# A gated linear unit projected block by block, with the two context blocks first

### What is the reference?

```python
def _conv_mixers(h, w_in, sc_w, cf_b_in, cf_dw_w, cf_dw_b, cf_ln_g, cf_ln_b, w_out, b_out):
    u = h @ w_in                                          # h: normed and modulated x, width 1024
    gate_b, gate_c, xa = u[..., :512], u[..., 512:1024], u[..., 1024:1536]
    ub = u[..., 1536:] + cf_b_in
    ya = gate_b * _depthwise_conv(gate_c * xa, sc_w)      # 3 taps
    z = ub[..., :512] * jax.nn.sigmoid(ub[..., 512:])     # the gated unit
    z = _depthwise_conv(z, cf_dw_w) + cf_dw_b             # 31 taps
    z = jax.nn.silu(_layernorm(z, cf_ln_g, cf_ln_b))
    return jnp.concatenate([ya, z], axis=-1) @ w_out + b_out

# per layer, context and latent tokens apart:
#   h = modulate(rmsnorm(x), shift, scale);  x = x + gate * rmsnorm(mixer(h))
#   h = modulate(rmsnorm(x), shift, scale);  x = x + gate * rmsnorm(swiglu(h))
# layer 0: mixer = _conv_mixers; layer 1: mixer = attention. shift, scale, gate = silu(c) @ ada_w + ada_b
```

### What was edited?

All four groups of a block are projected right after the block's norm, with four weight tiles, four padded buffers and eight (then four) modulation weight tiles placed over space that is still free. Only then do the taps of the four groups follow, with two sets of diagonals in turn; sixteen modulation chunks ride on the taps, one per tick. The first two sets of diagonals are written by VectorE after the first and the second block. The order of blocks in the first norms, the convolutions and the layer norm is context first. The host's arrangement of x and y keeps its old order.

```diff
@@ -21,15 +21,15 @@
 ARENA1 = 229344
 
 
-PADS31 = [15 + 512 * i for i in range(4)] + [2078, 2349]
-PADS3 = [1 + 512 * i for i in range(4)] + [2050, 2307]
+PADS31 = [2078, 2349] + [15 + 512 * i for i in range(4)]
+PADS3 = [2050, 2307] + [1 + 512 * i for i in range(4)]
 FFN_GROUPS = [[(0, 0, 512, 0), (512, 512, 512, 0), (2048, 1024, 256, 1)],
               [(1024, 0, 512, 0), (1536, 512, 512, 0), (2304, 1024, 256, 1)]]
...
-CONV_BLOCKS = LAT_BLOCKS + CTX_BLOCKS
+CONV_BLOCKS = CTX_BLOCKS + LAT_BLOCKS
 SWAP16 = [(i + 16) % 32 for i in range(32)]
...
@@ -269,12 +269,17 @@
 
     o = F0
     cat0 = sb("cat0", [128, 8, NT], BF16, at=o); o += 8 * NT * 2
-
-    awb0 = [sb("awb%d" % i, [128, 8, 256], BF16, at=F0 + i * 4096) for i in range(5)]
-    wout0 = sb("wout0", [128, 8, D], BF16, at=o); o += 16384
-    zpad = sb("zpad", [128, 2624], BF16, at=o)
+    wout0 = sb("wout0", [128, 8, D], BF16, at=o)
+
+    awb0 = [sb("awb%d" % i, [128, 8, 256], BF16, at=(o if i < 4 else F0 + 20480 - 16384) + i * 4096) for i in range(8)]
+    o += 16384
+
+    zpad = [sb("zpad%d" % i, [128, 2624], BF16, at=F0 + (i - 1) * 5248 if i else o) for i in range(4)]
     ppad = sb("ppad", [128, 2624], BF16, at=o); o += 5248
-    dg = sb("dg", [128, 34, 128], BF16, at=o); o += 34 * 256
+
+    dg = sb("dg", [128, 31, 128], BF16, at=o); o += 34 * 256
+    dgo = sb("dgo", [128, 31, 128], BF16, at=S0)
+    cw1 = [sb("cw1_%d" % i, [128, 8, 256], BF16, at=o + i * 4096 if i < 3 else NSW0) for i in range(4)]
     wst = [sb("wst%d" % i, [128, 8, 384], BF16, at=o + i * 6144) for i in range(2)]; o += 2 * 6144
 
 
...
@@ -559,9 +568,10 @@
 
         def ada(l, ng):
 
-            w, ld = (awb0[ng % 5], aw_ld[ng % 5]) if l == 0 else (awb1[ng % 4], aw1_ld[ng % 4])
-            b = ba.take(("ada", l, ng), mod_ok, (l, ng, 1))
-            for u in ba.free:
+            w, ld = (awb0[ada_slot(ng)], aw_ld[ada_slot(ng)]) if l == 0 else (awb1[ng % 4], aw1_ld[ng % 4])
+            bank = ba if l else bn
+            b = bank.take(("ada", l, ng), mod_ok, (l, ng, 1))
+            for u in bank.free:
                 pe.wait_ge(*u[0].at(u[1]))
             pe.wait_ge(*ld.at(ng))
             for j in range(2):
@@ -650,34 +660,34 @@
             side.push(norm(no), gap(no))
 
         last = len(CONV_BLOCKS) - 1
-        for ci in range(4):
-            pe.wait_ge(*wst_ld[ci % 2].at(ci))
-            for bi, (gt, grp, lt, n, v) in enumerate(CONV_BLOCKS):
-                if ci == 0:
-                    side.drain(bi + 1)
-                    pe.wait_ge(*nh.at((h_key(0, 0, gt), 7)))
+        for bi, (gt, grp, lt, n, v) in enumerate(CONV_BLOCKS):
+            side.drain(bi + 1)
+            pe.wait_ge(*nh.at((h_key(0, 0, gt), 7)))
+            for ci in range(4):
+                if bi == 0:
+                    pe.wait_ge(*cw1_ld[ci].at(0))
                 for half, who in ((0, "a"), (1, "s")):
                     b = bk.take((who, ci, bi), zg, (ci, bi))
                     for u in bk.free:
                         pe.wait_ge(*u[0].at(u[1]))
                     for kc in range(8):
-                        i = pe.matmul(ps[b][:, :n], wst[ci % 2][:, kc, half * 128:(half + 1) * 128],
+                        i = pe.matmul(ps[b][:, :n], cw1[ci][:, kc, half * 128:(half + 1) * 128],
                                       HB[grp][:, kc, lt:lt + n], start=(kc == 0), stop=(kc == 7))
                     i.then_inc(*cin.inc((who, ci, bi)))
-                if ci:
                     side.tick()
-            if ci == 0:
-                for ng in range(8, 24):
-                    side.push(ada(0, ng), 2, 1)
+        for ng in range(8, 24):
+            side.push(ada(0, ng), 1, 1)
+        for ci in range(4):
             pe.wait_ge(*dgs.at(("dw", ci)))
             for bi, (gt, grp, lt, n, v) in enumerate(CONV_BLOCKS):
-                pe.wait_ge(*zg.at((ci, min(bi + 1, last))))
+                pe.wait_ge(*zg.at((ci, last)))
                 b = bk.take(("dw", ci, bi), dwv, (ci, bi))
                 for u in bk.free:
                     pe.wait_ge(*u[0].at(u[1]))
                 p0 = PADS31[bi] - 15
                 for j in range(31):
-                    i = pe.matmul(ps[b][:, :n], dg[:, j, :], zpad[:, p0 + j:p0 + j + n], start=(j == 0), stop=(j == 30))
+                    i = pe.matmul(ps[b][:, :n], (dg, dgo)[ci % 2][:, j, :], zpad[ci][:, p0 + j:p0 + j + n],
+                                  start=(j == 0), stop=(j == 30))
                 i.then_inc(*dwm.inc((ci, bi)))
                 side.tick()
         side.drain()
...
@@ -1080,21 +1090,19 @@
             side.push(norm(no), gap(no))
 
         last = len(CONV_BLOCKS) - 1
+        for bi, (gt, grp, lt, n, v) in enumerate(CONV_BLOCKS):
+            side.drain(bi + 1)
+            for ci in range(4):
+                side.tick()
+                if bi:
+                    act.wait_ge(*zg.at((ci, bi - 1)))
+                act.wait_ge(*cin.at(("s", ci, bi)))
+                act.activation(tmpf[ci][:, :n], ps[bk.of[("s", ci, bi)]][:, :n], AF.Sigmoid, bias=cv("cfbin", 4 + ci), scale=1.0
+                               ).then_inc(*cact.inc(("s", ci, bi)))
+                side.tick()
+        for ng in range(8, 24):
+            side.push(idle(2), 1, 1)
         for ci in range(4):
-            for bi, (gt, grp, lt, n, v) in enumerate(CONV_BLOCKS):
-                if ci == 0:
-                    side.drain(bi + 1)
-                k = ci * 6 + bi
-                if k >= 4:
-                    act.wait_ge(*zg.at(((k - 4) // 6, (k - 4) % 6)))
-                act.wait_ge(*cin.at(("s", ci, bi)))
-                act.activation(tmpf[k % 4][:, :n], ps[bk.of[("s", ci, bi)]][:, :n], AF.Sigmoid, bias=cv("cfbin", 4 + ci), scale=1.0
-                               ).then_inc(*cact.inc(("s", ci, bi)))
-                if ci:
-                    side.tick()
-            if ci == 0:
-                for ng in range(8, 24):
-                    side.push(idle(2), 2, 1)
             for bi, (gt, grp, lt, n, v) in enumerate(CONV_BLOCKS):
                 act.wait_ge(*dwm.at((ci, bi)))
                 act.activation(cat0[:, 4 + ci, gt:gt + n], ps[bk.of[("dw", ci, bi)]][:, :n], AF.Identity, bias=cv("dwb", ci), scale=1.0
...
         dve.wait_ge(*c_ld.at("all"))
+        dve.wait_ge(*const_ok.at("all"))
+
+        def taps(ci):
+            for j in range(31):
+                dve.tensor_scalar((dg, dgo)[ci % 2][:, j, :], ident_b[:], cv("dww", j * 4 + ci), None, ALU.mult
+                                  ).then_inc(*dgs.inc(("dw", ci)))
+
         for ng in range(8):
             side.push(ada(0, ng), 2, 1)
...
         last = len(CONV_BLOCKS) - 1
+        for bi, (gt, grp, lt, n, v) in enumerate(CONV_BLOCKS):
+            side.drain(bi + 1)
+            for ci in range(4):
+                side.tick()
+                dve.wait_ge(*cact.at(("s", ci, bi)))
+                dve.scalar_tensor_tensor(zpad[ci][:, PADS31[bi]:PADS31[bi] + n], ps[bk.of[("a", ci, bi)]][:, :n], cv("cfbin", ci),
+                                         tmpf[ci][:, :n], ALU.add, ALU.mult).then_inc(*zg.inc((ci, bi)))
+                side.tick()
+            if bi == 0:
+                taps(0)
+            elif bi == 1:
+                taps(1)
+        for ng in range(8, 24):
+            side.push(ada(0, ng), 1, 1)
         for ci in range(4):
-            if ci:
-                dve.wait_ge(*dwm.at((ci - 1, last)))
-            for j in range(31):
-                dve.tensor_scalar(dg[:, j, :], ident_b[:], cv("dww", j * 4 + ci), None, ALU.mult).then_inc(*dgs.inc(("dw", ci)))
-            for bi, (gt, grp, lt, n, v) in enumerate(CONV_BLOCKS):
-                if ci == 0:
-                    side.drain(bi + 1)
-                k = ci * 6 + bi
-                dve.wait_ge(*cact.at(("s", ci, bi)))
-                dve.scalar_tensor_tensor(zpad[:, PADS31[bi]:PADS31[bi] + n], ps[bk.of[("a", ci, bi)]][:, :n], cv("cfbin", ci),
-                                         tmpf[k % 4][:, :n], ALU.add, ALU.mult).then_inc(*zg.inc((ci, bi)))
-                if ci:
-                    side.tick()
-            if ci == 0:
-                for ng in range(8, 24):
-                    side.push(ada(0, ng), 2, 1)
             for bi in range(last + 1):
                 side.tick()
+
+            if ci < 3:
+                dve.wait_ge(*dwm.at((ci, last)))
+            if ci < 2:
+                taps(ci + 2)
+            elif ci == 2:
...
         def ada0(ng):
-            if ng >= 5:
-                pool.wait_ge(*ada_mm.at((0, ng - 5)))
-            pool.dma_start(out=awb0[ng % 5][:], in_=ada_w_d[0, ng]).then_inc(*aw_ld[ng % 5].inc(ng, 16))
+            if ng >= 8:
+
+                pool.wait_ge(*ada_mm.at((0, ng - 4 if ng >= 12 else ng - 8)))
+            pool.dma_start(out=awb0[ada_slot(ng)][:], in_=ada_w_d[0, ng]).then_inc(*aw_ld[ada_slot(ng)].inc(ng, 16))
 
         for ng in range(8):
             ada0(ng)
```

(71 more changed lines are left out.)

### What does the profiler show before the change?

The page is one execution under the profiler, slowest core; times in us unless marked ns, Lnnn a source line. Parts: engine busy times, 40 slices in busy tenths (PEclk is TensorE's granted clock), DMA queues, the critical chain, the costliest instruction groups (busy, mean ns, idle before and its releaser), DMA issues.

```text
span 2798.2 us, 40031 instructions; the slowest of 8 cores (2782.1 to 2798.2 us)
## 1 busy us (share of the span) xinstructions
PE 2503.5 (89%) x13592; PEld 1241.0 (44%) x13592; DVE 1143.7 (41%) x1793; ACT 1386.1 (50%) x1922; POOL 180.2 (6%) x253
## 2 busy tenths in 40 slices
PE   2599999799999999946668999999997999999995
PEld 1155555355555555523333333333333555555552
DVE  2311253634300541065565556666646452024204
ACT  2711164645312551154558999999965562133112
POOL 1000000001000000031230000000000000000100
PEclk9599999788999999978889999999998999999998
DMA  9245013278833463353200000000132564246532
GB/s 203 93 91 80 12 24 53 79 177 159 172 56 67 102 162 55 63 124 85 72 25 14 1 1 1 1 1 1 31 83 76 149 146 97 52 75 154 106 61 105
DMA packets 63906, 217.48 MB, mean 78 GB/s; under 512 B 6112, under 2 KB 31040, under 8 KB 58592
## 3 DMA queue, kind: packets, MB, share of 16 engines
q0 software_dynamic: 32080, 109.56, 23.7%
q1 hardware_dynamic: 31632, 105.37, 11.2%
HBM read 277.69 MB, written 43.06 MB: 115 GB/s over the span
## 4 chain that ended last, share of the span: by engine, by line
PE 77%; DVE 9%; issue 4%; DMA 4%; ACT 4%; POOL 1%; SPq 0%; DVEq 0%; ACTq 0%; POOLq 0%
PE psum L613 27%; PE psum L634 13%; PE psum L891 10%; PE psum L909 8%; PE psum L680 5%; PE psum L587 3%; PE psum L664 3%; PE psum L719 2%; DVE ntmp L1295 2%; PE psum L531 2%; DVE xblk L1298 2%; DVE ntmp L1615 1%; PE psum L729 1%; DVE ntmp L1325 1%; DMA awb<-ada_w 1%
## 5 line engine op out<-in xcount | busy, mean ns | idle before, releaser
L613 PE MATMUL psum<-HB,wgu 128*128 128x512 bf16 (+1 forms) x4224 | 785.4, 348 | 0.0
L1269 ACT ACTIVATE pT<-psum 128x1024 bf16<-128x1024 f32 (+1 forms) x608 | 560.2, 999 | 32.5 <-PE psum L891 27.3
L613 PEld LDWEIGHTS psum<-HB,wgu 128*128 128x128 bf16 x4224 | 415.8, 99 | 358.1 <-issue 42.1
L1383 DVE TENSOR_TENSOR actb<-psum,tmpf 128x512 bf16<-128x512 f32 (+1 forms) x264 | 158.7, 602 | 681.7 <-PE psum L613 617.7
L1054 ACT ACTIVATE tmpf<-psum 128x512 f32<-128x512 f32 (+1 forms) x264 | 138.1, 524 | 425.7 <-PE psum L613 425.4
L1615 DVE RECIPROCAL ntmp<-psum 64x512 f32<-64x512 f32 x80 | 268.4, 3355 | 159.0 <-PE psum L909 158.2
L634 PE MATMUL psum<-actb,wdb 128*128 128x512 bf16 (+1 forms) x1716 | 310.2, 344 | 0.0
L634 PEld LDWEIGHTS psum<-actb,wdb 128*128 128x128 bf16 x1716 | 167.9, 98 | 141.2
L1063 ACT ACTIVATE HB<-psum 128x512 bf16<-128x512 f32 (+1 forms) x96 | 50.5, 526 | 320.9 <-PE psum L634 320.9
L1295 DVE SCALAR_TENSOR_TENSOR ntmp<-HB,Gcoef,nrs 128x512 f32<-128x512 bf16 (+1 forms) x168 | 112.6, 670 | 225.8 <-ACT nrs L976 198.2
L891 PE MATMUL psum<-HB,KM 96*128 96x512 bf16 (+1 forms) x608 | 176.9, 371 | 5.6 <-issue 3.9
(11 more groups left out here) (208 smaller groups left out, 2332.6 us busy)
## 6 DMA issues: line engine op xcount, KB each, us to landing
wgu<-wgu POOLq DMA_DIRECT2D x88, 512.0 KB, 6.6
x_scr<-xblk SPq DMA_DIRECT2D x12, 2048.0 KB, 8.7
xblk<-x_scr SPq DMA_DIRECT2D x12, 2048.0 KB, 11.5
wdb<-wdn POOLq DMA_DIRECT2D x26, 704.0 KB, 7.1
xblk<-x SPq DMA_DIRECT2D x8, 2048.0 KB, 10.1
awb<-ada_w POOLq DMA_DIRECT2D x24, 512.0 KB, 14.3
awbx<-ada_w POOLq DMA_DIRECT2D x24, 512.0 KB, 11.5
x_scr<-xblk SPq DMA_DIRECT2D x6, 1024.0 KB, 10.6
```

What stands on the lines that cost most here:

```text
L613: i = pe.matmul(ps[b][:, :n], wgu[s][:, kc, half * 128:(half + 1) * 128], HB[gi][:, kc, lt:lt + n], start=(kc == 0), stop=(kc == 7))
L1269: act.activation(pT[u % 4][:, :, :n], psum[:, b:b + 2, :n], AF.Exp, scale=0.125 if HEADS[j][0] == "g" else 96.0 ** -0.5).then_inc(*pe_x.in ...
L1383: dve.tensor_tensor(actb[:, hc, lt:lt + n], ps[bk.of[("u", l, hc, gt)]][:, :n], tmpf[t_i % 4][:, :n], ALU.mult).then_inc(*hid.inc((l, hc, ...
```

### How long did it take before?

| | |
|---|---|
| time, median of 3 | 2796.47 us (lowest 2794.57) |
| the profiled execution's own time | 2799.74 us |
| its span, slowest core | 2798.2 us (cores 2782.1 to 2798.2) |
| TensorE busy with matmuls | 2503.5 us, 89% |
| ScalarE busy | 1386.1 us, 50% |
| VectorE busy | 1143.7 us, 41% |
| TensorE's share of the chain that ended last | 77% |
| gated unit's projection in that chain (L664) | 3% |
| 31 taps in that chain (L680) | 5% |

### What was predicted before the run?

At the program's front TensorE waits for the first norms, paced near 17 us by ScalarE and the x loads. Moving three passes there saves 51.8 + 4 - 5 = 51 us, giving 2745 us, range 2725 to 2768.

### What happened to the run time?

Change in run time: -1.3%.

The changed kernel took 2758.41, 2760.46 and 2761.77 us, the kernel before 2794.57 and 2796.47 us; the ratio is 0.9874, with a 95% interval of 0.9845 to 0.9902, so 27 to 43 us less. The gain is smaller than the 51 us of the sum, and the start of the taps, the point on which the sum turned, is far off.

A forecast was written before the change was run, and what follows sets the result against it.

The forecast's parts named there:

- the 51 us of the sum: Front of the program: total predicted saving, 51.8 us of projection passes plus 4 us of stalls minus 5 us later taps.
- what leaves the taps' stage: Taps' stage: three projection passes, 5 x 3.45 x 3 = 51.8 us, plus two short stalls, 4 us, move into the norms.
- the sooner first norm: Start of the norms: two smaller first loads and sums not behind a weight load start it some 15 us sooner.
- the taps thus start near 147 instead of 142: End of the norm stage: depthwise taps start only about 5 us later, with all four passes projected.
- a pace near 17 us, about as before, set by ScalarE and the x loads together: Norm stage, per latent block: TensorE needs 13.8 us plus norm sums; ScalarE gains three sigmoids of 617 ns.
- Squares that wait for x ahead of sigmoids: ScalarE in the norm stage: a cost counted with the diagonals in the rest, given no size of its own.
- The last latent block's projection, 10 us longer than one pass, now ends the stage: Between norms and taps: the last latent block's four-pass projection adds 10 us before the taps.
- the diagonals between the norms: VectorE between norms: the 31 taps written twice, counted with the waiting squares in the rest, no separate size.
- The rival: Norm stage: ScalarE waits for x and sums behind four projections; taps past 205, 2805 us; chance of slower 0.03.

### Why was the prediction right about the direction and too high in the gain?

The main cause of the gain is the one named: three of the four projection passes of the gated unit moved from between the taps into the first norms, where TensorE had stood idle. On the profiled core that took 53.7 us out of the taps' stage and started the taps 25.8 us later; in the mean of the cores the short convolution, which follows, began 28.4 us sooner (307.1 against 335.4 us). Projection by blocks with the old order of blocks gave a ratio of 0.9865, the new order alone 0.9992, both together 0.9874. The gain is the blocks', not the order's.

**Right: what leaves the taps' stage.** The forecast took out 51.8 us for three passes plus 4 us for stalls. From the first tap to the short convolution the chain shrank from 194.5 to 140.9 us, by 53.7 us.

**Right: the sooner first norm.** It was put at some 15 us, for two smaller first blocks and for norm sums that no longer stand behind a weight load. The first projection began at 48.9 instead of 62.0 us on the profiled core, 13.1 us sooner. Nearly all of that is the smaller blocks': in the mean of the cores the first projection began at 62.3 us in the kernel before, at 50.6 with the new order alone, at 59.2 with projection by blocks alone and at 50.1 with both.

**Wrong: the step "the taps thus start near 147 instead of 142".** They started at 168.00 us, so 25.8 us of the 53.7 us came back, not 5. The 147 was added up from 15 us for the sooner first norm, 10 us for a longer end of the stage, and some 10 us for the rest. Two of these terms were mis-sized. The end of the last norm's sums on TensorE (127.38 us before, 131.74 us after) parts them.

*The pace of the norms.* By the forecast's terms the last sums come about 5 us sooner, if all of the rest falls on the norms; they came 4.4 us later. The step that failed is "a pace near 17 us, about as before, set by ScalarE and the x loads together". That took the loads as overlapped with the norms, as they were before, with 2.8 us of waiting. "Squares that wait for x ahead of sigmoids" was named among the costs, but as a remainder. It was a main cost: ScalarE waited 26.9 us for x, the squares got their x at 63.07, 82.18, 100.94 and 124.09 us, and the sums of the last four norms ended 19.9 us apart in the mean.

*The end of the stage.* "The last latent block's projection, 10 us longer than one pass, now ends the stage": from the last norm's sums to the taps it was 14.8 us before and 36.3 us after, 21.5 us longer, and on each of the eight cores it grew by those 21.5 us. The norms run two blocks ahead of the projections, so 168 of the 384 projection matmuls, two and a half blocks of them, were still to come behind the last sums. The two misses, 9.4 and 11.5 us, make the 21 us between 147 and 168.

The cause of the slower pace is the order of waits in the streams. With four sigmoids and four products per block, the squares that wait for x stand between sigmoids, and the reads that free the other x buffer stand between products. So a late x delays a sigmoid, this a product, this the reads, and these the next load. The Trainium skill, in "PSUM — Partial Sum Buffer", section "Engine vs sequencer instructions", says that the queues of ScalarE and VectorE are strictly first in, first out; the trace agrees, with a sigmoid that began only after squares that had waited 13.5 us for x. TensorE is held up in the same way: it waited 35.1 us in front of the sums of later norms for their squares (30.4 us before, with a quarter of the projections to do), while projections of a block that was ready at 92.0 us stood behind these sums and began at 114.8 us. A third x buffer, with all work and order kept, cut ScalarE's waits to 3.6 to 9.1 us on seven of eight cores, TensorE's waits for squares from 34.0 to 22.6 us in the mean of the cores, and started the short convolution 13.8 us sooner. This shows what the loads' turn-taking cost. That the order in the streams is what ties them is read from the trace; a kernel with the squares moved behind the sigmoids, or the sums behind the projections that are ready, was not run.

**Too small: the diagonals between the norms.** Two sets of 31 instructions, 5.1 us each, were counted among the small costs. Written ahead of the norms they saved 5.9 us alone. With the third buffer as well the short convolution began 23.9 us sooner than in the changed kernel.

**Met by luck: the 147.** With the third buffer alone the sums of the last four norms ended 17.0 us apart, the forecast's pace, and the taps still started at 153.8 us, behind the same 36.3 us of projections. With the diagonals ahead as well the sums ended 14.3 us apart, the taps started at 143.9 us, and the time, 2736 to 2740 us, fell a little below the forecast 2745. There a faster pace than forecast makes up for the longer end; the sum behind the number does not hold in that kernel either.

**What came later.** The short convolution starts 28.4 us sooner in the mean of the cores, the mean span is 36.3 us shorter. The other 8 us are not shown to be the change's: from that milestone to the end of the mean span the kernel before took 2453.9 us in its profiled execution, but 2447.5 us with only the block order changed, against 2446.0 us after. Two cores of the kernel before were late in the first layer's wide matmuls; one of them had a granted clock of 0.79 from 540 to 640 us, where another core had 0.96. Why that clock differs was not followed up.

**The rival** (norms and projections taking turns outright, taps past 205 us, 2805 us) had part of the mechanism and too large a size: turns were taken by loads and norms, TensorE waited in front of sums, and the projections still overlapped with the norms.

### What carries over to other kernels?

When work is put between the steps of a pipeline, look at which waits now stand ahead of it in each engine's stream, and follow them round: if the wait for a load leads through two engines to the release of the buffer for the next load, two buffers are no longer two. Cost the stage by the cycle from one landing of a load to the next, not only by each engine's busy time. Count also the work that is still to come when the last wait is over: here it was 36 us of projections, and neither the third buffer nor the diagonals written ahead shortened it. A third buffer in space that is idle at that moment, and set-up work placed where its engine waits anyway, can nearly double such a gain: here the two together brought 24 us on top of the 28 us of the change.

### What did the runs show of the hardware?

The third load of x, 2 MB, took 14.8 us in the changed kernel and 19.35 us with the third buffer, where it was issued 10 us earlier; the other queue, with the weights, moved 1.4 MB during the first and 2.2 MB during the second. The later loads of the changed kernel took 8.5 to 10.0 us; beside the one of 9.6 us the other queue moved nothing. The Trainium skill, in "Trainium Kernel Development and Optimization", section "Key Constraints", says that transfers issued from different engines' queues run on the same 16 DMA engines and interleave; these durations agree. So issuing the load earlier brought its data only 5.5 us earlier on those two cores (38.09 + 19.35 = 57.44 against 48.16 + 14.77 = 62.93 us). The cores also spread in this stage: the first projection began between 61.5 and 63.3 us on the eight cores of the kernel before, between 47.8 and 57.7 us in the changed kernel and between 47.4 and 59.7 us with the third buffer. There the core that sets the time was one of the late ones (53.8 us). Why they spread was not followed up.
